# Three weight buffers of two parts instead of two of three, and TensorE programs without loops

### What is the reference?

```python
# first block: two layers, each with a projection in and one out
proj = h @ w_in            # 18 chunks, then 24 in the second layer
...
y @ w_out                  # 8 chunks each
# second block
proj = jnp.einsum('bld,de->ble', xn, w_in[layer])                    # 25 chunks
...
h = h + jnp.einsum('ble,ed->bld', y, w_out[layer])                   # 8 chunks
a = jnp.square(jax.nn.relu(jnp.einsum('bld,df->blf', hn, w_ff1[layer])))   # 32 chunks
h = h + jnp.einsum('blf,fd->bld', a, w_ff2[layer])                   # 32 chunks
```

### What was edited?

`WRAW`, `WH` and `WL` get three buffers each, and `WL` lies at the address of `WRAW`, so that the subtraction overwrites its first operand; the memory taken stays 24 KB per partition. Both DMAs of chunk c now wait until TensorE has finished chunk c-3. GpSimd issues the rounding DMA of chunk c before the subtraction of chunk c-1. The initialization of the attention tiles that stood behind chunk `C_OUT2` stands behind the following one. TensorE's loops are unrolled, with constants in place of counters in the waits; VectorE's loop and the other engines' are as before.

```diff
-        WRAW = fixed("WRAW", [P, 2, D])
-        WH = fixed("WH", [P, 2, D], F32R)
-        WL = fixed("WL", [P, 2, D], F32R)
+        o_wl = top[0]
+        WRAW = fixed("WRAW", [P, NW, D])
+        WL = at("WL", [P, NW, D], o_wl, F32R)
+        WH = fixed("WH", [P, NW, D], F32R)
...
             def load(c):
-                if c >= 2:
-                    sp.wait_ge(w_ready, c - 1)
-                sp.dma_start(WRAW[:, c % 2, :], weights[c]).then_inc(w_in[c % 2], 16)
+                u = c % NW
+                if c >= NW:
+                    sp.wait_ge(psum_full, FREED[c - NW])
+                sp.dma_start(WRAW[:, u, :], weights[c]).then_inc(w_in[u], 16)
...
-            def split(c, u):
-
-                g.dma_start(WH[:, u, :], weights[c]).then_inc(w_hi, 16)
-                pool.wait_ge(w_in[u], 16 * (c // 2 + 1))
-                pool.wait_ge(w_hi, 16 * (c + 1))
+            def high(c):
+
+                u = c % NW
+                if c >= NW:
+                    pool.wait_ge(psum_full, FREED[c - NW])
+                g.dma_start(WH[:, u, :], weights[c]).then_inc(w_hi[u], 16)
+
+            def low(c):
+
+                u, n = c % NW, c // NW + 1
+                pool.wait_ge(w_in[u], 16 * n)
+                pool.wait_ge(w_hi[u], 16 * n)
                 g.tensor_tensor(WL[:, u, :], WRAW[:, u, :], WH[:, u, :].bitcast(F32), ALU.subtract)\
                     .then_inc(w_ready, 1)
...
             for c in range(C_END):
-                if c >= 2:
-                    pool.wait_ge(psum_full, freed[c - 2])
-                split(c, c % 2)
+                high(c)
+                if c >= 1:
+                    low(c - 1)
...
-                if c == C_OUT2:
+                if c == C_OUT2 + 1:
...
+            low(C_END - 1)
...
-                if norm_n is not None:
-                    one(c, None)
-                    one(c + 1, None)
-                    norm(norm_n)
-                    c, n = c + 2, n - 2
-                with pe.Fori(0, n // 2) as i:
-                    for u in range(2):
-                        one(c + u, i)
+                for j in range(n):
+                    if norm_n is not None and j == 2:
+                        norm(norm_n)
+                    chunk(c + j, sp, bank(4 + (c + j) % 2)[:, 0:MA] if meta else None)
...
-                with pe.Fori(0, 3) as i:
-                    for g in range(2):
-                        first_kind(c + 2 * FG * g, use + 3 * FG * g, g + 1, i)
-                        second_kind(c + 2 * FG * g + FG, use + 3 * FG * g + FG, g, i)
...
+                for g in range(NG - 1):
+                    first_kind(c, use, g + 1)
+                    second_kind(c + FG, use + FG, g)
+                    c, use = c + 2 * FG, use + 3 * FG
```

More of the change, by code:

```diff
@@ L70 @@
 NGAIN = 10
+NW = 3
 N_PRE0, N_POST0, N_PRE1, N_LN, N_POST1, N_MIX, N_MLP = range(7)
@@ L231, in build @@
         gfin_in = sem("gfin_in")
-        w_in = [sem("w_in0"), sem("w_in1")]
-        w_hi = sem("w_hi")
+        w_in = [sem(f"w_in{u}") for u in range(NW)]
+        w_hi = [sem(f"w_hi{u}") for u in range(NW)]
         w_ready = sem("w_ready")
@@ L361, in build @@
         TURNS = {2 * PER_HEAD * (c - 1) + n: 2 * c + e for c in range(1, PAIRS) for e, n in ((0, 16), (1, 25))}
+        FREED = [USE0 + c + 1 for c in range(C_MLP)]
+        order = ["A"] * FG
+        for n in range(NG - 1):
+            order += ["A"] * FG + ["B"] * FG
+        order += ["B"] * FG
+        for kind in order:
+            FREED.append(FREED[-1] + (1 if kind == "A" else 2))
         @block.sync
@@ L595, in three, with chunk @@
                 return m
-            def chunk(c, i, sp, meta_dst=None):
-                u = c % 2
+            def chunk(c, sp, meta_dst=None):
+                u = c % NW
                 use = USE0 + c
-                n = 0 if i is None else i * 2
-                pe.wait_ge(w_ready, n + (c + 1))
-                pe.wait_ge(evacuated, n + (use - 1))
+                pe.wait_ge(w_ready, c + 1)
+                pe.wait_ge(evacuated, use - 1)
                 for k in range(KD):
@@ L617, in dense @@
             def dense(c, n, sp, meta=False, norm_n=None):
-                def one(c, i):
-                    chunk(c, i, sp, bank(4 + c % 2)[:, 0:MA] if meta else None)
-                if norm_n is not None:
-                    one(c, None)
-                    one(c + 1, None)
-                    norm(norm_n)
-                    c, n = c + 2, n - 2
-                with pe.Fori(0, n // 2) as i:
-                    for u in range(2):
-                        one(c + u, i)
+                for j in range(n):
+                    if norm_n is not None and j == 2:
+                        norm(norm_n)
+                    chunk(c + j, sp, bank(4 + (c + j) % 2)[:, 0:MA] if meta else None)
             def norm(n):
@@ L875, in out2 @@
                 c = C_OUT2 + n
-                u, use = c % 2, USE0 + c
+                u, use = c % NW, USE0 + c
                 pe.wait_ge(w_ready, c + 1)
@@ L893, in mlp, with first_kind @@
             def mlp():
-                def first_kind(c, use, g, i=None):
+                def first_kind(c, use, g):
                     for j in range(FG):
@@ L898, in first_kind, with second_kind @@
                             norm(N_MLP)
-                        n_w, n_u = (0, 0) if i is None else (i * 16, i * 24)
                         cc, uu = c + j, use + j
-                        pe.wait_ge(w_ready, n_w + (cc + 1))
-                        pe.wait_ge(evacuated, n_u + (uu - 1))
+                        pe.wait_ge(w_ready, cc + 1)
+                        pe.wait_ge(evacuated, uu - 1)
                         for k in range(KD):
                             pe.wait_ge(x_split, KD * SP_MLP + k + 1)
-                            m = three(slot(uu), WH[:, cc % 2, k * P:(k + 1) * P], WL[:, cc % 2, k * P:(k + 1) * P],
+                            m = three(slot(uu), WH[:, cc % NW, k * P:(k + 1) * P], WL[:, cc % NW, k * P:(k + 1) * P],
                                       XH[:, k, :], XL[:, k, :], k == 0, k == KD - 1)
                         m.then_inc(psum_full, 1)
-                def second_kind(c, use, g, i=None):
+                def second_kind(c, use, g):
                     gp = g % 2
                     for j in range(FG):
-                        n_w, n_u, n_g = (0, 0, 0) if i is None else (i * 16, i * 24, i * (2 * FG))
                         cc = c + j
-                        pe.wait_ge(w_ready, n_w + (cc + 1))
+                        pe.wait_ge(w_ready, cc + 1)
                         for e in range(2):
                             uu = use + 2 * j + e
-                            pe.wait_ge(evacuated, n_u + (uu - 1))
+                            pe.wait_ge(evacuated, uu - 1)
                             for k in range(FG):
-                                pe.wait_ge(a_split, n_g + (FG * g + k + 1))
+                                pe.wait_ge(a_split, FG * g + k + 1)
                                 w0 = (e * FG + k) * P
-                                m = three(slot(uu), WH[:, cc % 2, w0:w0 + P], WL[:, cc % 2, w0:w0 + P],
+                                m = three(slot(uu), WH[:, cc % NW, w0:w0 + P], WL[:, cc % NW, w0:w0 + P],
                                           AH[:, gp, k, :], AL[:, gp, k, :], k == 0, k == FG - 1)
@@ L928, in mlp @@
                 c, use = c + FG, use + FG
-                with pe.Fori(0, 3) as i:
-                    for g in range(2):
-                        first_kind(c + 2 * FG * g, use + 3 * FG * g, g + 1, i)
-                        second_kind(c + 2 * FG * g + FG, use + 3 * FG * g + FG, g, i)
[L933 to L937, removed]
+                for g in range(NG - 1):
+                    first_kind(c, use, g + 1)
+                    second_kind(c + FG, use + FG, g)
+                    c, use = c + 2 * FG, use + 3 * FG
+                second_kind(c, use, NG - 1)
+                return use + 2 * FG
             def turn_out(use):
@@ L963, in _ @@
             heads_conv(0)
-            chunk(C_IN2 + I_F, None, SP_IN2, bank(4 + I_F % 2)[:, 0:MA])
+            chunk(C_IN2 + I_F, SP_IN2, bank(4 + I_F % 2)[:, 0:MA])
             heads_conv(1)
@@ L967, in _ @@
                 c = C_IN2 + I_V + n
-                chunk(c, None, SP_IN2, bank(4 + c % 2)[:, 0:MA])
+                chunk(c, SP_IN2, bank(4 + c % 2)[:, 0:MA])
                 if n == 0:
@@ L975, in _ @@
                     heads_conv(3)
-            chunk(C_IN2 + I_K, None, SP_IN2, bank(4 + (C_IN2 + I_K) % 2)[:, 0:MA])
+            chunk(C_IN2 + I_K, SP_IN2, bank(4 + (C_IN2 + I_K) % 2)[:, 0:MA])
             for t in range(9, 12):
                 value_turn(t)
-            chunk(C_IN2 + I_K + 1, None, SP_IN2, bank(4 + (C_IN2 + I_K + 1) % 2)[:, 0:MA])
+            chunk(C_IN2 + I_K + 1, SP_IN2, bank(4 + (C_IN2 + I_K + 1) % 2)[:, 0:MA])
             dense(C_IN2 + I_K + 2, 2, SP_IN2, meta=True)
             for n in range(4):
```

(2 more changed lines are left out.)

### Where does the old version spend its time?

How to read it: one execution, slowest core, us unless ns; L and a number is a source line. 1 busy time by engine, 2 the same in 40 slices (tenths; PEclk the granted TensorE clock), 3 DMA queues, 4 the chain that set the end, 5 groups by cost and what they waited for, 6 DMA issues and landing times.

```text
span 2460.7 us, 23096 instructions
## 1 busy us (share of the span) xinstructions
PE 2149.5 (87%) x9596; PEld 1704.1 (69%) x9596; DVE 1118.3 (45%) x1222; ACT 414.0 (17%) x591; POOL 494.7 (20%) x379
## 2 busy tenths in 40 slices
PE   6999889699777516969999898999999999999997
PEld 5787678477666305758788654567788888888886
DVE  4133461659999996272562245531421222122123
ACT  3001350221101013130020043311211011001001
POOL 2222002122121100212223210012222222222220
PEclk9999689899999857979999888999999999999998
DMA  4233002122222100314222342232232323332332
GB/s 150 77 96 100 9 3 85 51 71 82 68 68 69 51 0 27 100 36 145 94 70 86 91 100 61 62 113 93 69 102 94 93 97 95 100 96 95 95 96 101
DMA packets 53462, 196.55 MB, mean 80 GB/s; under 512 B 6993, under 2 KB 7249, under 8 KB 52865
## 3 DMA queue, kind: packets, MB, share of 16 engines
q1 hardware_dynamic: 30144, 113.56, 14.7%
q0 software_dynamic: 22320, 81.27, 11.0%
q10 hardware_dynamic: 912, 0.51, 0.1%
HBM read 172.02 MB, written 8.46 MB: 73 GB/s over the span
## 4 chain that ended last, share of the span: by engine, by line
PE 71%; DVE 23%; ACT 2%; issue 2%; DMA 2%; SPq 1%; POOL 0%; DVEq 0%; ACTq 0%; POOLq 0%
PE PS L593 60%; DVE PS L1462 12%; PE PS L827 2%; PE PS L675 1%; PE PS L701 1%; PE PS L759 1%; DVE X L1438 1%; DVE Y L1436 1%; DVE SMALL L1600 1%; PE PS L805 1%; DVE XL L1275 1%; PE PS L639 1%; PE PS L840 1%; DVE SSUM L1285 1%; PE PS L806 1%
## 5 line engine op out<-in xcount | busy, mean ns | idle before, releaser
L593 PE MATMUL PS<-XH,WH 128*128 128x512 f32 x1440 | 462.3, 403 | 103.8 <-DVE G L1300 23.1
L507 POOL TENSOR_TENSOR WL<-WRAW,WH 128x1024 fp32r<-128x1024 f32 x155 | 378.3, 2441 | 531.1 <-DMA WH<-weights 531.1
L593 PE MATMUL PS<-XL,WH 128*128 128x512 f32 x1440 | 456.6, 399 | 0.0
L593 PE MATMUL PS<-XH,WL 128*128 128x512 f32 x1440 | 455.4, 398 | 0.0
L593 PEld LDWEIGHTS PS<-XH,WH 128*128 128x128 f32 x1440 | 276.4, 194 | 175.4 <-issue 30.5
L504 POOL DMA_DIRECT2D WH<-weights x155 | 89.0, 574 | 1374.5 <-PE PS L593 1365.7
L593 PEld LDWEIGHTS PS<-XL,WH 128*128 128x128 f32 x1440 | 278.7, 194 | 60.1
L593 PEld LDWEIGHTS PS<-XH,WL 128*128 128x128 f32 x1440 | 278.5, 193 | 60.1
L1462 DVE SCALAR_TENSOR_TENSOR PS<-G,TAPW,PS 128x1024 f32<-128x1024 f32 x232 | 299.3, 1290 | 8.1
L1727 DVE TENSOR_TENSOR X<-X,PS 128x1024 f32<-128x1024 f32 x64 | 78.2, 1221 | 249.3 <-PE PS L593 249.3
L593 PE MATMUL PS<-XHM,WH 128*128 128x512 f32 (+1 forms) x536 | 156.9, 354 | 18.4 <-DVE XLM L1275 15.6
(11 more groups left out here) (227 smaller groups left out, 2307.3 us busy)
## 6 DMA issues: line engine op xcount, KB each, us to landing
WRAW<-weights SPq DMA_DIRECT2D x155, 512.0 KB, 3.4
WH<-weights POOLq DMA_DIRECT2D x155, 512.0 KB, 3.8
XTOK<-x SPq DMA_DIRECT2D x8, 512.0 KB, 7.7
x_kept<-X SPq DMA_DIRECT2D x2, 2048.0 KB, 12.3
QQ<-QH SPq DMA_DIRECT2D x16, 256.0 KB, 5.0
X<-x_kept SPq DMA_DIRECT2D x2, 2048.0 KB, 10.9
out<-OT SPq DMA_DIRECT2D x8, 512.0 KB, 2.6
KE<-KH SPq DMA_DIRECT2D x8, 260.0 KB
```

Of the source, the lines that this page charges most:

```text
L507: g.tensor_tensor(WL[:, u, :], WRAW[:, u, :], WH[:, u, :].bitcast(F32), ALU.subtract)\
L593: m = nc.tensor.matmul(dst[:, a:b], w, v[:, a:b], start=first and n == 0, stop=last and n == 2)
```

### How fast was the old version?

| | |
|---|---|
| median of 3 runs | 2457.03 us (2455.25 to 2468.23) |
| profiled execution, own time | 2462.53 us |
| its span | 2460.7 us |
| granted TensorE clock, mean | 0.923 |
| busy: TensorE matmul | 2149.5 us (87%) |
| busy: VectorE / GpSimd / ScalarE | 1118.3 / 494.7 / 414.0 us |
| DMA, mean over the span | 80 GB/s |

### What was predicted before the run?

The prediction took TensorE to bound the kernel nearly everywhere the change acts. Gains of 3.3 us and 2.3 us summed to 5.6 us less, with nothing counted against them, for a forecast of 2451 us, range 2439 to 2462 us.

### What happened to the run time?

The kernel needs nearly the same time, 0.35% more.

The changed kernel took 2469.43 us (median of 20 runs, 2466.27 to 2478.97); the kernel before, on the same chips, 2465.01 us. The ratio is 1.0035, interval 1.0025 to 1.0045: slower by 8.6 us (0.0035 x 2465), and outside the range that was predicted.

The account below looks back on a forecast made before the run.

Parts of the forecast that it names:

- TensorE waits for weights only once: Over the whole span, TensorE's wait for the low part of the weights is one wait of 5.1 us.
- The one wait: At the start of the third output-projection chunk: a third buffer lets its transfers finish early, 3.3 us gained of 6.2 us.
- 20 us and more each: Over the whole span, TensorE's waits for VectorE results were put at this size, against 5.1 us for the low part.
- The two back edges of the long loop: TensorE stands from 1950.37 to 1951.65 us and 2126.92 to 2127.94 us; written out, these 2.3 us may go.
- Written-out code may cost 0.3 us for each chunk from the short loops: Instruction fetch beside the weights, some 70 chunks: 2472 us if each paid; chance of over 0.5% slower 0.08.
- The subtraction falls where VectorE evacuates: Right behind a chunk's end the two may slow each other; subtractions at stage edges unchanged in number, so nothing counted.
- The lead of a supply that is already early is only lengthened: Weight supply, whole kernel: TensorE almost never waits for it, so the change lengthens a lead already there.
- The two gains in the sum of 5.6 us: 3.3 us at the third output-projection chunk and 2.3 us at two back edges of the long loop.

### Why was the prediction wrong?

The prediction was 2451 us, no real difference, in a range of 2439 to 2462 us, which is 0.993 to 1.002 of the 2457.03 us that it started from. The kernel became slower by a ratio of 1.0035, 8.6 us. The main cause is two side effects of about equal size, each taken away alone by one edit: a store in SyncE's queue that the change put behind a later event (9.5 us in the trace; with the store put one load earlier the ratio fell from 1.0035 to 0.9999), and GpSimd's subtraction moved onto VectorE's busy moments (7.4 us in the convolution stage; with the subtraction put back behind its own DMA the ratio fell to 1.0). With both edits the changed kernel ran at 0.996 of the time before.

- *TensorE waits for weights only once, so a longer lead has little to give.* Right. The one wait fell from 5.1 us to 1.93 us, by 3.2 us; 3.3 us had been predicted. GpSimd's order, which puts that subtraction behind the freeing of an earlier chunk, held the rest, as said. One reading in this step was wrong without harm: the waits for VectorE of "20 us and more each" are totals of groups, 23.1 us in seven waits of at most 4.6 us.
- *The two back edges of the long loop, 2.3 us, may go.* Right, and rather small: with the loops written out and nothing else changed the kernel took 2456.41 us against 2458.75 us, a ratio of 0.9987, and the feed-forward stage 681.27 us instead of 684.02 us.
- *Written-out code may cost 0.3 us for each chunk from the short loops.* This was the strongest way to a slower time that I named, and it did not happen: 768 matmuls took 176.96 us in a loop and 176.65 us without.
- *The subtraction falls where VectorE evacuates, but the number of subtractions at stage edges is unchanged, so I count nothing.* This is the first step that failed. The collision was seen and priced at zero by counting subtractions; what counts is which VectorE operation each one meets. Before, the subtraction started some 4 us behind the end of a chunk and met none of the gated products; in the changed kernel it started 0.9 us behind it and met four of the eight. VectorE's operations with two operands in SBUF, the on-chip memory, went in the mean from 1226 to 2145 ns (gated products, the elementwise products of the convolution stage) and from 1218 to 2650 ns (low part of the hidden activations). The second group, 45 us in total, lies in a stage that TensorE bounds and cost nothing: that stage got shorter. The first lies on the path of a stage that VectorE bounds, and its 7.4 us appeared in full. At two of the norms a running sum on the path took 3.17 us instead of 1.23 us, and ahead of the value chunks one product on the path took 3.23 us instead of 1.24 us.
- *The lead of a supply that is already early is only lengthened.* This is the second step that failed. I looked at what the new waits do to weights and not at what else stands in SyncE's queue. The load ahead of the store now waits for TensorE to end a chunk, and the store is issued behind it. The store of the cumulated forget gates went from 1264.77 to 1277.80 us, VectorE could not free an accumulator, and TensorE stood 13.32 us ahead of its third value chunk instead of 3.81 us.

The two gains in the sum of 5.6 us were thus real, and two losses of 9.5 and 7.4 us were missing, three times as much. That the time still lay within the 0.5% forecast as most likely is no support for the sum. With both side effects put right the kernel gained 9.8 us (0.4%; 6.6 to 13.0 us by the interval), more than 5.6 us: in that trace the feed-forward stage took 680.01 us instead of 684.02 us and the wait of 5.1 us was gone. The sum by terms does not close to the microsecond: the first block's attention is 8.63 us shorter in the changed kernel's profile, at a granted clock of 0.86 against 0.79, and the stretch behind it, with its norms, 3.48 us longer, at 0.83 against 0.93.

### What carries over to other kernels?

When a wait in a queue is moved to another event, list what else stands behind it in that queue, and ask of each entry who waits for it: a prefetch that can afford to wait can hold back a store that cannot. When work on GpSimd is moved in time, look which VectorE operations it will run beside, and whether the stage is bound by VectorE; that TensorE never waits for the result does not make the moment free. Here the extra buffer and the written-out loops were together worth 0.4% once both were put right; the written-out loops alone were worth 0.13%.

### What did the runs show of the hardware?

- When a VectorE operation with two operands in SBUF met GpSimd's subtraction, one of the two ended as if it had begun only when the other was done. Where VectorE was recorded first (1822.34 us, kernel before), it took its usual 1.23 us and the subtraction 2.81 us, ending 2.26 us behind it. Where the subtraction was recorded first (1895.27 us, kernel after), it took 2.42 us and the same operation 3.23 us, ending 1.10 us behind it.
- Two of the gated products lost although they are recorded 0.48 and 0.31 us ahead of the subtraction: 3929 ns and 3.75 us, more than the operation (1.23 us) and a subtraction (2.35 us) together. They too ended 1.1 us behind it.
- A VectorE copy within SBUF with one operand was hit too: the padding copies went from 687 to 2534 ns. The convolution's taps, with an operand in the accumulator memory, kept their time (1290 ns in the mean, 232 of them, before and after).
- TensorE's loops over two chunks cost 0.3 us at most (176.96 against 176.65 us for 768 matmuls), while TensorE stood for 1.3 and 1.0 us at the two back edges of the loop over sixteen chunks; written out, the stage had no such gap.
